# A hybrid encoder on one core: the first token tile's router product placed in the second tile's norm, the row sums ahead of the fetched rows, and five more convolution taps ahead of the second gating

### What does this kernel compute?

```python
def conformer_conv(x, ...):
    h = x @ pw1_w + pw1_b
    a, g = jnp.split(h, 2, axis=-1)
    h = a * jax.nn.sigmoid(g)                      # gating
    h = depthwise_conv(h, dw_w, width=31) + dw_b   # 31 taps
    h = jax.nn.silu(layer_norm(h, norm_g, norm_b))
    return h @ pw2_w + pw2_b

def moe_swiglu(x, router, w_gate, w_up, w_down):
    logits = xt @ router                           # 256 x 1024 @ 1024 x 8
    top_v, top_i = lax.top_k(logits, 2)
    gates = jax.nn.softmax(top_v, axis=-1)
    y = 0
    for e in range(8):
        y = y + combine[:, e:e + 1] * swiglu(xt, w_gate[e], w_up[e], w_down[e])
    return y

# layer 1:
x = layer_norm(alpha * x + conformer_conv(x))
x = layer_norm(alpha * x + moe_swiglu(x))
```

### What does the change do?

Three parts. The tile-0 half of the router product is moved into `transpose_x(3)`, behind the first tile's eight transposes: ScalarE copies that tile's transposed columns (two copies of 128x512) ahead of its last early panel, and the second tile's copies, split over ScalarE and VectorE as before, are half as wide. On TensorE all eight `row_sums` stand ahead of the transposes of the fetched rows, where four of them stood behind; on VectorE the row numbers of experts 1 to 7 stand ahead of the rest of the gathered rows. On VectorE 18 taps instead of 13 of its own convolution stand ahead of the second gating.

```diff
@@ -217,6 +217,7 @@
         crstd_diag, crstd_psum = sem("crstd_diag"), sem("crstd_psum")
         act_out, z_hi, z_lo = sem("act_out"), sem("z_hi"), sem("z_lo")
         x_scaled = sem("x_scaled")
+        router_psum0, router_in0 = sem("router_psum0"), sem("router_in0")
         logits_psum, gate_arg_ready, gate_exp_ready = sem("logits_psum"), sem("gate_arg_ready"), sem("gate_exp_ready")
         chosen_ready, slot_psum, routed = sem("chosen_ready"), sem("slot_psum"), sem("routed")
         rows_zero, moe_zero = sem("rows_zero"), sem("moe_zero")
@@ -299,6 +300,9 @@
             t = consts[:, col + tt * 32:col + tt * 32 + 32]
             return t.unsqueeze(1).unsqueeze(1).broadcast_to([P, n, 2, 32]) if col == C_COS else \
                 t.unsqueeze(1).broadcast_to([P, n, 32])
+
+        def rows_of(b, n, tt):
+            return psum[:, 4 + b:4 + b + n, :].rearrange("p b (k t) -> p (b k) t", t=T)[:, :, tt * P:tt * P + P]
 
         def quarter(t, k):
             return t[:, 0, 512 * k:512 * k + 512]
@@ -688,12 +692,14 @@
                 nc.scalar.activation(xT_hi[:, 2 * i:2 * i + 2, :], cv_sq[:, 2 * i:2 * i + 2, :], ACT.Copy).then_inc(z_hi, 1)
             round_panel(N_PW2 + 3)
             round_panel(N_MOE)
+
+            act.wait_ge(router_psum0, 1)
+            for b in (0, 2):
+                nc.scalar.activation(router_x[:, 2 * b:2 * b + 4, 0:P], rows_of(b, 2, 0), ACT.Copy).then_inc(router_in0, 1)
             round_panel(N_MOE + 1)
-
             for b in (0, 2):
                 act.wait_ge(xT_psum, 12 + b + 1)
-                nc.scalar.activation(router_x[:, 2 * b:2 * b + 2, :].rearrange("p k t -> p (k t)"), bank(4 + b),
-                                     ACT.Copy).then_inc(rx_act, 1)
+                nc.scalar.activation(router_x[:, 2 * b:2 * b + 2, P:T], rows_of(b, 1, 1), ACT.Copy).then_inc(rx_act, 1)
 
             nc.scalar.preload_act_table(ACT.Exp)
             act.wait_ge(gate_arg_ready, 1)
@@ -993,9 +999,9 @@
             dve.wait_ge(glu_done, 4)
             convolve(0, 11)
             rest_panel(N_PW1 + 7)
-            convolve(11, 13)
+            convolve(11, 18)
             gated(1)
-            convolve(13, TAPS)
+            convolve(18, TAPS)
 
             by_token = lambda b, n: bank(b, 0, T).unsqueeze(1).broadcast_to([P, n, T])
             quarters = [slice(2 * i, 2 * i + 2) for i in range(4)]
@@ -1028,8 +1034,7 @@
             layer_norm(2, lambda tt, k: bank(2 * tt + k), 1.0, summed(2, N_PW2 + 4))
             for b in (1, 3):
                 dve.wait_ge(xT_psum, 12 + b + 1)
-                nc.vector.tensor_copy(router_x[:, 2 * b:2 * b + 2, :].rearrange("p k t -> p (k t)"),
-                                      bank(4 + b)).then_inc(rx_dve, 1)
+                nc.vector.tensor_copy(router_x[:, 2 * b:2 * b + 2, P:T], rows_of(b, 1, 1)).then_inc(rx_dve, 1)
             rest_panel(N_MOE + 1)
 
 
@@ -1073,9 +1078,9 @@
             step(nc.vector.tensor_scalar(gate_arg[:, :], gate_exp[:, :], 1.0, None, ALU.add))
             step(nc.vector.reciprocal(gates[:, :, 0], gate_arg[:, :]))
             step(nc.vector.tensor_tensor(gates[:, :, 1], gates[:, :, 0], gate_exp[:, :], ALU.mult))
-            rest_gathered(0)
             dve.wait_ge(row_psum, EXPERTS)
             row_numbers(1, EXPERTS - 1)
+            rest_gathered(0)
             dve.wait_ge(routed, 1)
             with dve.Fori(0, EXPERTS) as e:
                 both_tiles = dve.value_load(two_tiles[0:1, bass.ds(e, 1)], min_val=0, max_val=1)
@@ -1164,6 +1169,17 @@
                 at = (slice(None), kt, slice(tt * P, tt * P + P))
                 return xT_hi[at], xT_lo[at]
 
+            def router_product(tt):
+
+                if tt == 0:
+                    pe.wait_ge(router_in, 16)
+                    pe.wait_ge(router_in0, 2)
+                for kt in range(KT):
+                    last = nc.tensor.matmul(bank(1, tt * EXPERTS, (tt + 1) * EXPERTS),
+                                            router_x[:, kt, tt * P:tt * P + P], router[:, kt, :],
+                                            start=kt == 0, stop=kt == KT - 1)
+                return last
+
             def transpose_x(r):
 
 
@@ -1175,7 +1191,10 @@
                 if r:
                     pe.wait_ge(x_ready, 4 * (r - 1) + 2)
                     for kt in range(KT):
-                        put(kt, 0)
+                        last = put(kt, 0)
+                    if r == 3:
+                        last.then_inc(router_psum0, 1)
+                        router_product(0)
                 for b in range(4):
                     if r:
                         pe.wait_ge(x_ready, 4 * (r - 1) + (3 if b < 2 else 4))
@@ -1455,15 +1474,9 @@
             transpose_x(3)
 
 
-            pe.wait_ge(router_in, 16)
             pe.wait_ge(rx_act, 2)
             pe.wait_ge(rx_dve, 2)
-            for tt in range(TT):
-                for kt in range(KT):
-                    last = nc.tensor.matmul(bank(1, tt * EXPERTS, (tt + 1) * EXPERTS),
-                                            router_x[:, kt, tt * P:tt * P + P], router[:, kt, :],
-                                            start=kt == 0, stop=kt == KT - 1)
-            last.then_inc(logits_psum, 1)
+            router_product(1).then_inc(logits_psum, 1)
 
             pe.wait_ge(chosen_ready, 1)
             nc.tensor.matmul(bank(2, 0, EXPERTS), tri, chosen[:, 0, :], start=True, stop=True)
@@ -1487,13 +1500,11 @@
                                                 row_of[:, tt, e, :], start=tt == 0, stop=tt == 1)
                 last.then_inc(row_psum, 1)
 
-            for e in range(4):
+            for e in range(EXPERTS):
                 row_sums(e)
             pe.wait_ge(rows_in[0], 16)
             for last in transpose_rows(0, 0):
                 last.then_inc(xg_psum, 1)
-            for e in range(4, EXPERTS):
-                row_sums(e)
             with pe.Fori(0, EXPERTS) as e:
                 both_tiles = pe.value_load(two_tiles[0:1, bass.ds(e, 1)], min_val=0, max_val=1)
                 with pe.If(both_tiles > 0):
```

### What did one profiled run look like?

How to read it: one execution, slowest core, us unless ns; L and a number is a source line. 1 busy time by engine, 2 the same in 40 slices (tenths; PEclk the granted TensorE clock), 3 DMA queues, 4 the chain that set the end, 5 groups by cost and what they waited for, 6 DMA issues and landing times.

```text
span 1669.5 us, 19993 instructions
## 1 busy us (share of the span) xinstructions
PE 1567.6 (94%) x7453; PEld 1267.4 (76%) x7454; DVE 1174.1 (70%) x910; ACT 921.1 (55%) x706; POOL 128.6 (8%) x101
## 2 busy tenths in 40 slices
PE   7789999999878999999997999999999999999993
PEld 6567888879567888888885887887887887887882
DVE  4775444457674887444444888888888888888886
ACT  3635343333243776333434777777777777777772
POOL 1003000002411001000001001001001001001000
PEclk9899999999986999999998999999999999999997
DMA  9337555544534998555554999999999999999992
GB/s 282 113 126 214 183 195 182 178 149 153 160 126 144 374 365 304 199 176 176 191 187 148 361 367 350 362 364 353 373 364 353 379 366 350 373 365 361 363 359 76
DMA packets 190582, 440.94 MB, mean 264 GB/s; under 512 B 11845, under 2 KB 15102, under 8 KB 190529
## 3 DMA queue, kind: packets, MB, share of 16 engines
q1 hardware_dynamic: 182320, 428.79, 73.0%
q0 software_dynamic: 6928, 10.24, 1.9%
q10 hardware_dynamic: 1280, 1.16, 0.3%
HBM read 439.76 MB, written 10.49 MB: 270 GB/s over the span
## 4 chain that ended last, share of the span: by engine, by line
PE 89%; DVE 6%; issue 1%; ACT 1%; POOL 1%; DMA 1%; ACTq 0%; SPq 0%; DVEq 0%; POOLq 0%
PE psum L1111 28%; PE psum L1113 28%; PE psum L1112 28%; PE psum L1292 2%; POOL tap_mats L457 1%; DVE w_lo L729 1%; ACT w_hi L520 1%; PE psum L1426 1%; PE psum L1364 1%; DVE probs L782 1%; DVE row_max L787 1%; DVE stats L832 1%; DMA X<-in_x_dram 0%; DVE X L846 0%; PE psum L1463 0%
## 5 line engine op out<-in xcount | busy, mean ns | idle before, releaser
L729 DVE TENSOR_TENSOR w_lo<-raw,w_hi 128x2048 fp32r<-128x2048 f32 x401 | 918.1, 2295 | 321.2 <-ACT w_hi L520 315.8
L520 ACT ACTIVATE w_hi<-raw 128x2048 fp32r<-128x2048 f32 x401 | 766.9, 1915 | 362.4 <-PE psum L1113 333.3
L1111 PE MATMUL psum<-w_hi,xg_hi 128*128 128x512 f32 x1008 | 405.3, 402 | 11.6 <-issue 9.5
L1113 PE MATMUL psum<-w_hi,xg_lo 128*128 128x512 f32 x1008 | 401.3, 398 | 0.0
L1112 PE MATMUL psum<-w_lo,xg_hi 128*128 128x512 f32 x1008 | 398.7, 396 | 0.0
L1111 PE MATMUL psum<-w_hi,hT_hi 128*128 128x512 f32 x616 | 245.5, 398 | 4.8 <-DVE hT_lo L874 4.8
L1113 PE MATMUL psum<-w_hi,hT_lo 128*128 128x512 f32 x616 | 245.1, 398 | 0.0
L1112 PE MATMUL psum<-w_lo,hT_hi 128*128 128x512 f32 x616 | 244.2, 396 | 0.0
L1111 PEld LDWEIGHTS psum<-w_hi,xg_hi 128*128 128x128 f32 x1008 | 190.3, 189 | 59.9 <-issue 11.7
L1113 PEld LDWEIGHTS psum<-w_hi,xg_lo 128*128 128x128 f32 x1008 | 190.3, 189 | 46.0
L1112 PEld LDWEIGHTS psum<-w_lo,xg_hi 128*128 128x128 f32 x1008 | 190.5, 189 | 44.5
(11 more groups left out here) (173 smaller groups left out, 1000.2 us busy)
## 6 DMA issues: line engine op xcount, KB each, us to landing
raw<-in_moe_w_gate_dram SPq DMA_DIRECT2D x114, 1024.0 KB, 7.3
raw<-in_moe_w_up_dram SPq DMA_DIRECT2D x112, 1024.0 KB, 7.0
raw<-in_moe_w_down_dram SPq DMA_DIRECT2D x112, 1024.0 KB, 7.0
raw<-in_ffn_w_gate_dram SPq DMA_DIRECT2D x14, 1024.0 KB, 5.1
raw<-in_ffn_w_up_dram SPq DMA_DIRECT2D x14, 1024.0 KB, 5.1
raw<-in_ffn_w_down_dram SPq DMA_DIRECT2D x14, 1024.0 KB, 4.8
raw<-in_conv_pw_w_dram SPq DMA_DIRECT2D x12, 1024.0 KB, 5.0
raw<-in_attn_w_qkv_dram SPq DMA_DIRECT2D x5, 1024.0 KB, 13.4
```

What stands on the lines that cost most here:

```text
L520: nc.scalar.activation(w_hi[:, n0 % SPLIT, :], raw[:, n0 % RAW, :], ACT.Copy).then_inc(hi_ready, 1)
L729: nc.vector.tensor_tensor(w_lo[:, n0 % SPLIT, :], raw[:, n0 % RAW, :], w_hi[:, n0 % SPLIT, :].bitcast(fp32), ALU.subtract).then_inc(lo_rea ...
L1111: nc.tensor.matmul(o, st[0], mv[0], start=start, stop=False)
L1113: return nc.tensor.matmul(o, st[1], mv[0], start=False, stop=stop)
```

### How fast was the old version?

| what | value |
|---|---|
| time, median of 3 (range) | 1671.63 us (1670.21 to 1671.78) |
| the profiled execution: its own time | 1671.32 us |
| its span in the profile | 1669.5 us |
| mean granted TensorE clock | 0.968 |
| PE busy | 1567.6 us (94%) |
| DVE busy | 1174.1 us (70%) |
| ACT busy | 921.1 us (55%) |
| POOL busy | 128.6 us (8%) |
| chain that ended last, by engine | PE 89%, DVE 6%, issue 1%, ACT 1%, POOL 1%, DMA 1% |

### What happened to the run time?

The kernel needs nearly the same time, 0.41% less.

The kernel after takes 1664.67 us (median of eight runs, 1661.35 to 1667.01) against 1671.7 us before: the ratio is 0.9959, with a 95% interval of 0.9946 to 0.9972, which is 4.7 to 9.0 us faster. The profiled execution took 1663.56 us, its span 1661.8 us, at a mean granted clock of 0.97. TensorE was busy for 1564.8 us (94%), VectorE for 1173.6 us (71%).

What follows compares the result with a forecast made beforehand. It took the kernel as a chain of waits between engines up to the first expert, then TensorE nearly always busy; 1.1 + 3.4 + 2.9 = 7.4 us off gave about 1664.3 us, between 1661.5 and 1667.8.

Steps and rivals of the forecast that it cites:

- The main cause: Router: half of TensorE's serial 6.98 us product, about 3.5 us, moves into a 3.5 us idle gap; 3.4 us counted.
- the half product would fit at the full clock: Router: started about 1.3 us into the gap, the half fits at the upper clock level; otherwise about 1 us is lost.
- the second tile's copies would shrink: Router: the second tile's copies get some 0.3 us shorter, making 3.8 us together with the moved half product.
- The cap on it: Router: the fetch can't start before the copy of X lands, about 508.85, so only 3.4 of 3.8 us count.
- The step that failed: Row sums: the 3.20 us behind the transposes go, some 0.3 us is lost ahead of them, gaining 2.9 us.
- about the 0.3 us that were forecast: Row sums: all eight, put ahead of the transposes, end some 0.3 us after the fetched rows have landed.
- The taps: Before the second gating: ten tap instructions fill 4.1 of VectorE's 4.58 us idle; TensorE's 1.10 us wait for GpSimd goes.
- The rival that would have given it all back: Experts: the weight stream paces them, an earlier start is waited off, leaving 1671 us; chance of the same time 0.12.

### Why was the prediction right in its total, and where its steps were wrong?

The change takes work out of a chain that runs from engine to engine between the convolution and the first expert. TensorE is busy nearly all the time from there on, so what the chain loses was to come off the end. 1664.3 us were forecast; 1664.67 us were measured, against 1671.7 us, an interval of 4.7 to 9.0 us faster. The forecast was a sum of three terms: 1.1 us for five taps moved ahead in VectorE's order, 3.4 us for half of the router's product moved into a gap, and 2.9 us for the row sums moved ahead of the fetched rows. In one trace before and one after, the stretches in which these lie gained 1.0, 3.7 and 1.3 us, and the stretch between the taps and the second token tile's transposes lost 0.6 us, which makes 5.35 us and not 7.4. The product and the taps worked as forecast where they lie; the row sums were counted too high, because work that ran beside them was left out. That the total came out so near is in part luck.

**The main cause: the router's product.** Half of its 6.98 us now runs while VectorE norms the second token tile, a gap of 3.5 us in which TensorE had done nothing. It begins 1.27 us into the gap, behind two copies of ScalarE, takes 1.92 us at the full clock, and ends 0.36 us before the next transposes are released. From those transposes to the logits' copy the time fell from 9.85 to 6.17 us. With this part alone the kernel took 1667.83 us against 1671.36 us, a ratio of 0.998 (0.9971 to 0.9989), with the same 6.17 us in its trace. The row sums and the taps together, without this part, made it 1.9 us faster (0.5 to 3.5), so by the times alone the intervals overlap; that the product is the larger share rests on the lengths in the traces. That the half product would fit at the full clock, and that the second tile's copies would shrink by some 0.3 us (0.70 to 0.44), held.

**The cap on it did not bind, by 0.3 us that one transfer landed earlier.** The forecast counted 3.4 of 3.8 us, because the fetch of the rows can't start before the copy of X has landed in HBM; in the kernel before that was 3.4 us ahead of the row numbers (508.85 against 512.27). The copy was issued 5.57 us behind the start of the second tile's transposes in the trace before and in the trace after, so moving the product does not move it (before, then after):

```profile
500.89 1.06 POOL L478 DMA_DIRECT2D x_rows<-X  x2
```

```profile
497.43 1.06 POOL L482 DMA_DIRECT2D x_rows<-X  x2
```

But it landed within 7.61 us of its issue instead of 7.96: by 505.04, while the row numbers were written by 505.12. With 7.96 us again the fetch would have waited for it by some 0.3 us, and the cap would have held as forecast. In the five traces the landing took 7.05 to 8.19 us, so that the whole 3.7 us came through was luck, with no more than 0.1 us to spare; a further gain between those transposes and the row numbers would wait for that copy.

**The step that failed: the row sums, 2.9 us forecast, 1.26 us measured.** Four of the eight row sums stood behind the transposes of the fetched rows and now stand ahead of them. Their 3.20 us were counted as if nothing else ran there. But under them ran the split of the fetched rows, which the first expert needs anyway: in the timeline of the kernel before, this line ends at 521.00, 1.35 us behind the transposes.

```profile
519.59 1.41 DVE L931 TENSOR_TENSOR xg_lo<-psum,xg_hi 128x512 fp32r<-128x512 f32 x2 [3.67 <-ACT xg_hi L638]
```

The sums ended at 522.85, so only 522.85 - 521.00 = 1.85 us of them stood out. Two small terms go off that. With all eight sums ahead the transposes start 0.31 us later behind the logits' copy (12.81 against 12.50 us), about the 0.3 us that were forecast, and from the end of the split to the first product it was 1.34 us, where 1.07 us had stood behind the last sum: 1.85 - 0.31 - 0.27 = 1.27 us, the measured gain within 0.01 us. With the row sums and the taps moved and the product left whole, the kernel took 1669.46 us against 1671.36 us (ratio 0.9988, 0.9979 to 0.9997), and the sums' stretch gained 1.6 us, not 2.9. And with the last of the eight sums put back behind the transposes TensorE was through with it 2.27 us before the first expert's product, and the stretch was 17.59 us against 17.49: that sum was hidden there, so work behind the transposes had been free in part.

**The taps: 1.1 us forecast, 1.0 us measured in their own stretch, 0.4 us with the one behind it.** Ten tap instructions of VectorE went into its idle time ahead of the second gating, which fell from 4.58 to 0.62 us without delaying the gating. What they free is GpSimd: its fifth tap matrix runs as long as VectorE does. In the rows of that line, before and after (ns, minimum, median and maximum of six), the maximum is this matrix:

```profile
L457 POOL TENSOR_TENSOR tap_mats<-consts,taps x6: 1907/2821/16213, 382.2 to 447.1; 128x1024 f32<-128x1024 f32 x6
```

```profile
L461 POOL TENSOR_TENSOR tap_mats<-consts,taps x6: 1904/2823/12257, 379.0 to 440.1; 128x1024 f32<-128x1024 f32 x6
```

16.21 us became 12.26 us, 3.95 us less, which is the ten taps at 0.40 us. TensorE had waited only 1.10 us for it, and so gained only about that, as forecast; what the products ahead of it still wait for is ScalarE's copies of the first convolved tiles (1.99 us, as before 1.83 us). The Trainium skill, SBUF — State Buffer, section "SBUF: two separate sides", says that VectorE and GpSimd share one pair of ports as an exclusive lock, which one of them gets for a whole instruction while the other is fully blocked. The trace agrees that GpSimd is held off: the matrix takes 16.21 and 12.26 us, and 1.9 us where VectorE stands still. But here it was held off over a whole run of VectorE's instructions and ended only 1.8 us behind that run (447.11 against 445.35 us before, 440.11 against 438.34 after).

What the forecast had no term for is the second pointwise product, which follows the convolution. From its first matmul to the first tile's transposes it took 23.56 us before and 24.14 us after, as TensorE's granted clock rose from 0.50 to 1.00 later: a matmul took 0.43 us for the first 3.7 us of it before and for the first 5.0 us after, and 0.23 us from there on. The windows of its start, before and after (stretch, length, busy time of PE, PEld, DVE, ACT and POOL, granted clock, DMA share, GB/s):

```profile
467.00:485.50 18.50, 18.31 (x73) 15.02 (x74) 11.62 (x9) 8.09 (x10) 0.00 (x0) 0.90 0.52 171
```

```profile
463.10:482.00 18.90, 18.86 (x73) 15.41 (x74) 11.48 (x8) 7.93 (x10) 0.00 (x0) 0.87 0.52 167
```

The product took 24.14 to 24.26 us in the three traces with the taps moved and 23.56 to 23.66 us in the two without; that the taps cause it, and how, is not shown. From the first tap products to the first tile's transposes the kernel after gained 0.4 us on the kernel before (63.20 against 63.62 us), and the two other kernels with the taps moved 0.6 and 0.8 us.

**The rival that would have given it all back** was that the experts are paced by the weight stream. From the first expert's product to the end it was 1145.6 us before and 1146.3 us after, and 1146.6 to 1147.7 us in the three other kernels that were run: an earlier start is not waited off as a whole. But all four are 0.7 to 2.1 us longer than the one trace of the kernel before, and with one trace of each this can't be told from scatter, so a loss of that size is not ruled out.

**What stays open.** The stretches of the traces sum to 5.35 us up to the first expert where the forecast had 7.4 and the times show 7.0 (4.7 to 9.0). The parts by themselves fit the smaller sum: with half of the product moved alone the kernel was 3.5 us faster, with the row sums and the taps moved alone 1.9 us, together 5.4 us. The rest is scatter as far as is known. What sets the 0.99 to 1.54 us between the last condition that the profile shows and the first expert's product was not found.

### What carries over to other kernels?

Work on the critical chain that depends on one half of a norm's output belongs into the gap while the other half is normed: that gap costs nothing and may still have the full clock, as it had here. Before counting work that stands last in a chain at its full length, look for what runs under it on the other engines and must be done anyway; only the part that sticks out is gained. A cap taken from the moment at which a transfer lands is as loose as that landing: here it scattered by 1.1 us from trace to trace, more than the 0.3 us that the cap was to cost.

### What did the runs show of the hardware?

Keeping TensorE at work in the gap did not keep its clock. The first half of the router's product, with eight columns in each matmul, ran at a granted clock of 1.00 until 491.50, and yet the transposes from 491.86 on took 1.97 us at 0.51, as long as before behind an idle gap of 3.5 us (1.97 us). It then stayed at 0.50 through a product of the same shape in which TensorE was busy for 3.55 of 3.60 us, and through the row sums, with two columns in each matmul, busy for 7.05 of 7.10 us:

```profile
503.90:511.00 7.10, 7.05 (x33) 7.08 (x34) 4.16 (x18) 1.91 (x1) 2.98 (x2) 0.50 0.06 15
...
515.50:519.20 3.70, 3.68 (x9) 2.92 (x10) 2.29 (x1) 0.94 (x1) 0.00 (x0) 0.50 0.03 7
519.20:700.00 180.80, 180.80 (x807) 145.80 (x806) 131.91 (x73) 111.83 (x74) 12.21 (x8) 1.00 0.86 307
```

It was back at 1.00 only within the first expert's products of 512 columns. Sixteen matmuls of this shape took 1.92 us at the upper level (2.4 GHz) in the product's first half and 3.55 us at the lower (1.2 GHz) in its second, so a piece of this work moved to where the clock is still up is worth nearly twice its length there.
